# Depthwise convolution of a two-block layer: fewer taps on TensorE, more on VectorE, ScalarE products summed by GpSimd, and a gate sigmoid by exp, log, exp

## The chip, the cores and the metric

The kernel runs on one core of one Trainium2 chip. A core has five engines with queues of their own: TensorE (PE in the profile; its weight loads are PEld), VectorE (DVE), ScalarE (ACT), GpSimd (POOL) and SyncE (SP), which here issues the DMAs. They wait for one another through semaphores. The metric is the device time of one execution in microseconds (us), as the median of several runs. All data is float32.

## The reference

Two blocks work on 512 tokens of width 1024. The first (convolution, latent attention and retention mixers) and the last part (16 experts, whose weights of some 554 MB are read from HBM) are not touched. The second block begins like this, cut to what matters:

```python
h = rms_norm_2(x, norm1_g)
z = h @ w_in                                  # 3*512 attention columns, then 2*512 convolution columns
q = rope(rms_norm_2(heads(z[..., 0:A]), q_norm_g), positions)      # same for k
attn = ...                                    # dilated attention over q, k, v
a, b = z[..., c0:c0 + 512], z[..., c0 + 512:c0 + 1024]
u = a * sigmoid(b)                            # the gate
u = depthwise_conv(u, dw_w, taps=31, pad=15) + dw_b
u = layer_norm(u, ln_g, ln_b)                 # over the 512 channels
conv = silu(u)
x = x + concatenate([attn, conv]) @ w_out
x = x + expert_choice_moe(rms_norm_2(x, norm2_g), ...)
```

Tap number s of the convolution multiplies the gated sequence, shifted by s tokens, with one weight per channel. The 31 products are summed.

## The kernel before

Everything in SBUF is carved out of one tensor, `arena`, and PSUM is `PS` with eight banks; so these names stand in the profile, and lines tell the pieces apart. The order of work on each engine is written by hand, engine by engine, and runs strictly in that order. Semaphores join the engines.

The place in question is the start of the second block. The channels of the convolution lie on partitions, in four blocks of 128 channels, each with 512 tokens. For block j TensorE projects the gate input b (`conv_in2(j, 0, ...)`) and then a (`conv_in2(j, 1, ...)`), each 8 matmuls of 512 columns, which stand in the trace as 16 records at line L1462. PSUM banks 0 to 3 take them in turn, so `conv_in2(2, ...)` waits until gate 0 is done (semaphore `cu_done` at 1), and `conv_in2(3, ...)` until gate 1 is. Then:

- ScalarE writes exp(-b) into `SCB` (L724, `b_exp`).
- VectorE's `silu` adds 1 (L928), takes the reciprocal (L930) and multiplies with a out of PSUM (L932) into `CU2` (`cu_done`).
- The 31 taps are split three ways. The first 16 (`SH * NPE`, SH = 4 and NPE = 4) are TensorE's: SyncE spreads shifted copies of `CU2` over partitions (`spread(b)`, 16 DMAs a block, L408), and `conv(b)` multiplies them with small diagonal weights in 16 matmuls with 32-column weights (L1824, 32 records). The next 12 (`DVT`) are VectorE's, in `taps(b)`: one TENSOR_SCALAR with the bias (L1201) and 11 SCALAR_TENSOR_TENSOR (L1205), each of them `CA = CU2_shifted * w + CA`, with both tensors in SBUF. The last 3 are GpSimd's, each a TENSOR_SCALAR into `LA` (L537) and a TENSOR_TENSOR that adds it to `CA` (L539), after VectorE's taps of the block (`dtap_done`); then `tap_done`.
- VectorE adds TensorE's part out of PSUM (L1259, `cv_done`), and the layer norm follows.

VectorE's order is: gate 0, taps(0), gate 1, taps(1), gate 2, taps(2), gate 3, then the first round of the attention's q and k (`for i in range(2 * NT)`), and taps(3) inside round 0. A round is: TENSOR_REDUCE of the squares (L1237), a refined reciprocal root (L858 to L863), scaling out of PSUM (L1244), and the rotation (L1249 to L1253, `zr_ready`). Rounds 0 to 3 end with L1259.

TensorE's order after the eight projections is: z(0), conv(0), z(1), turn_z(0), conv(1), z(2), turn_z(1), conv(2), z(3), turn_z(2), conv(3), z(4), turn_z(3), the mean of the layer norm, and so on to z(11). z(i) is a projection of 8 matmuls (L1462), turn_z(i) four transposes of round i (L1810), which wait for `zr_ready`. conv(0), conv(1), turn_z(0) and turn_z(1) wait for `cu_done` at 4 as well, because they write to banks that the gates read.

After z(11) comes the attention. When it is done, ScalarE's last copy (L788, `yt2_evac`) releases SyncE to load the experts' weights. A ring of buffers is filled and refilled as TensorE uses it, and the experts run to the end.

Of the kernel before, what the change touches and what calls it, by code (L numbers as in the profile page):

```python
# [28 lines left out]
ALU = mybir.AluOpType  # L29
ACT = mybir.ActivationFunctionType  # L30
# [5 lines left out]
S = 512  # L36
# [12 lines left out]
TAPS, PAD = 31, 15  # L49
SH, CG_W = 4, 32  # L50
NQ = 8
NPE = 4
DVT = SH * (NQ - 1 - NPE)
VTAPS = SH * (NQ - NPE) - 1
CW = S + SH * NQ
RW = S + SH * (NQ - 1)

E, CAP, FF = 16, 64, 2816
FH = FF // 2
# [22 lines left out]
PRE_AT = XOFF + NT * D  # L82
# [72 lines left out]
def build(nc, x, meta, wd, w_uq, w_ukv, w_router, w1, w3, w2, prm, ident_d, tab_d, iota_d, mask_d, out):  # L155
    with ExitStack() as ctx:
        A = ctx.enter_context(nc.sbuf_tensor("arena", [P, TOTAL], F32))
        PS = ctx.enter_context(nc.psum_tensor("PS", [P, 8, 512], F32))
# [148 lines left out]
        kT_psum qT_evac kT_evac e_psum e_free rr_ready rrT_psum rrT_evac sil_exp sil_one sil_sig f_psum cc_evac cx_done cz_done  # L307
        conv_y rs_psum ret_s ro_psum ro_sq ro_ms ro_v ro_exp yr_ready rv_evac s_psum nm_ready p_done pt_psum
        pt_evac ptm_evac ps_ready pv_psum yo_free op_psum xo_done
        dwd_ready dtap_done tap_done conv_psum f2_psum b_exp cu_done z_psum z_sq z_ms z_rs z_free zr_ready zT_psum zT_evac v_evac s2_psum nm2_ready  # L310
        p2_done pt2_psum pt2_evA pv2_psum ps2_ready yt2_evac cv_done ln_sum mean_psum cen_done lsq_done
        var_psum lv_ready lrs_done ly_ready y2_done op2_psum xo2_done h2n_ready h2T_psum h2T_ready lg_psum
        lg_sub lg_exp aff_ready ab_ready abT_psum cnt_done rank_done gates_ready sel_ready aux_ready gx_psum idg_psum idg_ready xt_ready xT_psum xe_ready s1_done hh_done
# [1 line left out]
        s = {n: sem(n) for n in names}  # L315
# [160 lines left out]
        @block.gpsimd  # L476
        def _(gp):
            own = Own(gp, s["gp_own"])
            gp.memset(ones, 1.0)
            gp.memset(eps, EPS)  # L480
            gp.memset(stat, 1.0)
            gp.memset(rstd, 1.0)
            gp.memset(var, 1.0)
            gp.memset(ms[0], 1.0)
            gp.memset(ms[1], 1.0)
            gp.memset(KR, 0.0).then_inc(s["gp_ready"], 1)

            gp.wait_ge(s["tab_in"], 112)
            gp.wait_ge(s["cst_in"], 16)
            gp.wait_ge(s["prm_in"], 16)  # L490
            qs = QH ** -0.5

            def gain(name, n, t):
                return prm_c(name, 0, n).unsqueeze(1).to_broadcast([P, t, n])

            gp.tensor_tensor(rq_a, mcc[:, 0:4, :], gain("qr", 32, 4), ALU.mult)
            gp.tensor_tensor(rq_b, mss[:, 0:4, :], gain("qrs", 32, 4), ALU.mult)
            gp.tensor_tensor(rk_a, mcc, gain("kr", 32, 5), ALU.mult)
            gp.tensor_tensor(rk_b, mss, gain("krs", 32, 5), ALU.mult)
# [12 lines left out]
            own(gp.tensor_scalar(tq_b, tq_b, HD ** -0.5, None, ALU.mult))  # L512
            own.settle()
            gp.memset(LN_ONES, 1.0 / S)
            gp.memset(CU2[:, :, 0:PAD], 0.0)
            gp.memset(CU2[:, :, PAD + S:CW], 0.0).then_inc(s["gp_ready"], 1)
            for b in range(4):
                if b == 2:
                    gp.wait_ge(s["ut_psum"], 5 + NT)
                w = prm_c("dw", b * NQ * SH, NPE * SH).unsqueeze(2).to_broadcast([P, NPE * SH, CG_W])  # L520
                pat = prm_c("pat", 0, CG_W).unsqueeze(1).to_broadcast([P, NPE * SH, CG_W])
                gp.tensor_tensor(DWD[b][:, 0:NPE * SH * CG_W].rearrange("p (n c) -> p n c", c=CG_W), w, pat, ALU.mult).then_inc(s["dwd_ready"], 1)

            def add_blocks(src, ready):
                for j in range(1, 4):
                    gp.wait_ge(s[ready], j + 1)
                    i = gp.tensor_tensor(LA, src[:, 0, :] if j == 1 else LA, src[:, j, :], ALU.add)
                    if j < 3:
                        own(i)
                        own.settle()  # L530
                i.then_inc(s["ln_sum"], 1)

            for b in range(4):
                gp.wait_ge(s["dtap_done"], b + 1)
                for j in range(DVT, VTAPS):
                    at = SH * NPE + j
                    own(gp.tensor_scalar(LA, CU2[:, b, at:at + S], prm_c("dwt", VTAPS * b + j), None, ALU.mult))  # L537
                    own.settle()
                    i = gp.tensor_tensor(CA[:, b, :], CA[:, b, :], LA, ALU.add)  # L539
                    if j < VTAPS - 1:  # L540
                        own(i)
                        own.settle()
                i.then_inc(s["tap_done"], 1)
                gp.wait_ge(s["tap_done"], b + 1)

            add_blocks(CA, "cv_done")
            gp.wait_ge(s["mean_psum"], 1)
            add_blocks(LSQ, "lsq_done")

        @block.scalar  # L550
        def _(act):
            own = Own(act, s["act_own"])
# [10 lines left out]
            for t in range(5):  # L563
                _, n = toks(t)
# [147 lines left out]
            for k, t in enumerate(TURNS):  # L712
# [4 lines left out]
                own.settle()  # L717
                rsqrt_seed(rstd[:, t:t + 1], stat[:, t:t + 1], 1.0 / D).then_inc(s["ustat"], 1)

            for j in range(4):  # L720
                act.wait_ge(s["f2_psum"], 2 * j + 1)
                if j >= 2:
                    act.wait_ge(s["cu_done"], j - 1)
                act.activation(SCB[j % 2], PS[:, (2 * j) % 4, :], ACT.Exp, scale=-1.0).then_inc(s["b_exp"], 1)  # L724


            def zT_out(i):
# [122 lines left out]
        def _(dve):  # L850
            own = Own(dve, s["dve_own"])
# [29 lines left out]
            for t in range(6):  # L881
                if t < 5:
                    _, n = toks(t)
# [3 lines left out]
                if t >= 1:  # L887
                    c, n = toks(t - 1)
# [33 lines left out]
            own(dve.tensor_tensor(KRT, KR, rk_a, ALU.mult))  # L922
            own.settle()
            own(dve.tensor_tensor(KRG, KRQ, KRT, ALU.add))

            def silu(e, z, dst):

                own(dve.tensor_scalar(e, e, 1.0, None, ALU.add))  # L928
                own.settle()
                own(dve.reciprocal(e, e))  # L930
                own.settle()
                return dve.tensor_tensor(dst, e, z, ALU.mult)  # L932
# [260 lines left out]
            rowT_out(NT - 1)  # L1193

            dve.wait_ge(s["gp_ready"], 3)
            def taps(b):

                dve.wait_ge(s["cu_done"], b + 1)
                dve.wait_ge(s["gp_ready"], 3)
                at = SH * NPE  # L1200
                i = dve.tensor_scalar(CA[:, b, :], CU2[:, b, at:at + S], prm_c("dwt", VTAPS * b), prm_c("dwb", b), ALU.mult, ALU.add)  # L1201
                for j in range(1, DVT):
                    own(i)
                    own.settle()
                    i = dve.scalar_tensor_tensor(CA[:, b, :], CU2[:, b, at + j:at + j + S], prm_c("dwt", VTAPS * b + j), CA[:, b, :], ALU.mult, ALU.add)  # L1205
                i.then_inc(s["dtap_done"], 1)

            for j in range(4):
                dve.wait_ge(s["b_exp"], j + 1)
                dve.wait_ge(s["f2_psum"], 2 * j + 2)  # L1210
                silu(SCB[j % 2], PS[:, (2 * j + 1) % 4, :], CU2[:, j, PAD:PAD + S]).then_inc(s["cu_done"], 1)
                if j < 3:
                    taps(j)

            def ln_affine(j):
                dve.wait_ge(s["cen_done"], 4)
# [14 lines left out]
            for i in range(2 * NT):  # L1231
# [19 lines left out]
                own(dve.tensor_tensor(t2[:, :, 32:64], xn[:, :, 0:32], rows(tb[:, t, 32:64], H2), ALU.mult))  # L1251
                own.settle()
                dve.tensor_tensor(t1, t1, t2, ALU.add).then_inc(s["zr_ready"], 1)  # L1253
                if i == 0:
                    taps(3)
                if i < 4:
                    dve.wait_ge(s["tap_done"], i + 1)
                    dve.wait_ge(s["conv_psum"], i + 1)
# [942 lines left out]
```

## Time and profile before

| | us |
|---|---|
| median of three runs | 1906.71 |
| lowest and highest | 1904.84 and 1906.79 |
| the profiled execution, its span from first to last instruction | 1904.8 |

| engine | busy us | share of the span |
|---|---|---|
| TensorE matmuls | 1745.2 | 92% |
| VectorE | 550.8 | 29% |
| ScalarE | 224.1 | 12% |
| GpSimd | 56.1 | 3% |

The shares are means over stages. The stretch of the change, about 363 to 440 us, is 4% of the span, and in it VectorE is busy nearly all the time. The chain that ended last is half DMA (weights of the experts, from about 813 us on), and before that mostly TensorE. A row such as `415.91 3.64 PE L1824 ... [2.41 <-DVE arena L932]` reads: start, duration, engine, line, operation, and in brackets the idle time of the engine before it and what ended it. A small `x` is a count of records.

### The profile page before, as it was taken

The page shows a single profiled execution, that of the slowest core. Times are in us where ns is not written, and L with a number is a line of the kernel's source. Part 1 is how long each engine was busy: PE and PEld are TensorE (multiplying, and loading weights), DVE is VectorE, ACT ScalarE, POOL GpSimd, SP SyncE. Part 2 cuts the span into 40 slices and gives each one's busy share as a digit, 9 for nine tenths or more (in the row PEclk, how much of TensorE's full clock was granted, in tenths as well). Part 3 has the DMA queues.
Part 4 walks back from the last instruction along what each step waited for, and adds up shares of the span by engine and source line. Part 5 has one row for each costly group of instructions (what it writes and reads, how often), then busy time and mean ns, then how long its engine had stood idle before and what let it go on. Part 6 is the DMA issues. An engine that isn't in the chain of part 4 may idle for free.

```text
span 1904.8 us, 20203 instructions
## 1 busy us (share of the span) xinstructions
PE 1745.2 (92%) x8202; PEld 774.4 (41%) x8202; DVE 550.8 (29%) x1479; ACT 224.1 (12%) x439; POOL 56.1 (3%) x61
## 2 busy tenths in 40 slices
PE   9999999999999999998988889898898988989888
PEld 8544575544465433332333323333333333323332
DVE  2343373496552322211212022121221112211111
ACT  2331151002471200000000000000000000000000
POOL 0000001053000000000000000000000000000000
PEclk9999999999999999999999999999999999999999
DMA  7102110261207699999999999999999999999998
GB/s 253 52 5 89 45 45 1 90 178 48 88 2 333 267 408 430 430 431 430 431 430 431 430 431 431 431 430 431 431 430 431 431 431 429 431 429 431 431 427 342
DMA packets 56579, 598.55 MB, mean 314 GB/s; under 512 B 6920, under 2 KB 16264, under 8 KB 30424
## 3 DMA queue, kind: packets, MB, share of 16 engines
q1 hardware_dynamic: 56536, 597.96, 75.1%
q8 instruction: 29, 0.48, 0.1%
q14 instruction: 14, 0.11, 0.0%
HBM read 591.42 MB, written 2.10 MB: 312 GB/s over the span
## 4 chain that ended last, share of the span: by engine, by line
DMA 50%; PE 42%; DVE 6%; ACT 1%; issue 1%; DVEq 0%; SPq 0%; ACTq 0%
DMA arena<-in_w 49%; PE PS L1462 10%; PE PS L2016 9%; PE PS L2068 6%; PE PS L1895 3%; PE PS L1731 3%; DVE arena L1205 2%; PE PS L1650 2%; PE PS L1647 2%; ACT arena L777 1%; PE PS L1636 1%; DVE arena L930 1%; PE PS L2083 1%; PE PS L1974 1%; PE PS L1530 1%
## 5 line engine op out<-in xcount | busy, mean ns | idle before, releaser
L2016 PE MATMUL PS<-arena 128*64 128x512 f32 (+1 forms) x3072 | 623.6, 560 | 102.6 <-DMA arena<-in_w 102.6
L2016 PEld LDWEIGHTS PS<-arena 128*64 128x64 f32 x3072 | 213.3, 137 | 507.1 <-issue 364.5
L2068 PE MATMUL PS<-arena 128*64 128x512 f32 x1408 | 320.6, 594 | 24.6 <-DMA arena<-in_w 12.4
L1462 PE MATMUL PS<-arena 128*128 128x512 f32 (+7 forms) x720 | 258.3, 516 | 0.5 <-DMA arena<-in_w_in 0.5
L2068 PEld LDWEIGHTS PS<-arena 128*64 128x64 f32 x1408 | 117.2, 137 | 218.3 <-issue 171.3
L1462 PEld LDWEIGHTS PS<-arena 128*128 128x128 f32 (+1 forms) x720 | 129.3, 187 | 119.5 <-issue 105.5
L1340 DVE TENSOR_SCALAR_CACHE_REDUCE arena<-PS,arena 128x128 f32<-128x128 f32 (+2 forms) x160 | 61.2, 428 | 271.2 <-PE PS L1933 271.2
L1431 DVE TENSOR_TENSOR arena<-arena,PS 128x1408 f32<-128x1408 f32 x16 | 25.9, 1621 | 333.8 <-PE PS L2016 333.8
L833 ACT ACTIVATE arena<-PS 128x1408 f32<-128x1408 f32 x16 | 21.5, 1344 | 733.3 <-PE PS L2016 733.3
L1440 DVE COPY arena<-PS 128x512 f32<-128x512 f32 x16 | 11.1, 692 | 326.2 <-PE PS L2068 326.2
L2083 PE MATMUL PS<-arena 64*128 64x512 f32 x256 | 75.6, 625 | 8.7 <-DVE arena L1423 8.0
L1449 DVE TENSOR_TENSOR arena<-arena,PS 128x512 f32<-128x512 f32 x126 | 76.8, 682 | 20.6 <-PE PS L2083 20.6
L827 ACT ACTIVATE arena<-PS 128x512 f32<-128x512 f32 (+1 forms) x17 | 9.7, 572 | 420.7 <-PE PS L1974 420.7
L1974 PE MATMUL PS<-arena 128*64 128x512 f32 (+1 forms) x272 | 57.7, 567 | 0.5 <-DVE arena L1366 0.5
L1895 PE MATMUL PS<-arena 128*128 128x512 f32 x128 | 57.4, 595 | 0.0
L1731 PE MATMUL PS<-arena 128*128 128x512 f32 x128 | 56.4, 593 | 0.0
L2083 PEld LDWEIGHTS PS<-arena 64*128 64x128 f32 x256 | 30.7, 185 | 42.5 <-DVE arena L1449 24.4
L1205 DVE SCALAR_TENSOR_TENSOR arena<-arena 128x512 f32<-128x512 f32 x44 | 36.4, 826 | 1.6
L1731 PEld LDWEIGHTS PS<-arena 128*128 128x128 f32 x128 | 23.7, 190 | 27.0 <-issue 27.0
L1895 PEld LDWEIGHTS PS<-arena 128*128 128x128 f32 x128 | 23.3, 190 | 24.6 <-issue 24.6
L1974 PEld LDWEIGHTS PS<-arena 128*64 128x64 f32 x272 | 19.9, 137 | 32.5 <-issue 31.9
L1436 DVE COPY arena<-PS 128x896 f32<-128x896 f32 x16 | 17.5, 1092 | 44.5 <-PE PS L2049 44.5
(265 smaller groups left out, 1208.5 us busy)
## 6 DMA issues: line engine op xcount, KB each, us to landing
arena<-in_w SPq DMA_DIRECT2D x181, 2816.0 KB, 34.3
arena<-in_w SPq DMA_DIRECT2D x20, 1408.0 KB, 11.6
arena<-in_w_in SPq DMA_DIRECT2D x6, 2048.0 KB, 8.4
arena<-in_w_in SPq DMA_DIRECT2D x8, 1024.0 KB, 6.6
arena<-in_w_out SPq DMA_DIRECT2D x4, 2048.0 KB, 7.9
arena<-arena SPq DMA_DIRECT2D x64, 67.5 KB, 2.5
arena<-in_tab SPq DMA_DIRECT2D x1, 2304.0 KB
arena<-in_x SPq DMA_DIRECT2D x4, 512.0 KB, 6.6
```

What stands on the lines that cost most here:

```text
L1205: i = dve.scalar_tensor_tensor(CA[:, b, :], CU2[:, b, at + j:at + j + S], prm_c("dwt", VTAPS * b + j), CA[:, b, :], ALU.mult, ALU.add)
L1340: return dve.tensor_scalar(into[:, 0:c1 - c0], PS[:, bank, c0:c1], value[:, t, :], None, op, ALU.add, accum_out=CNT[:, t, c:c + 1])
L1449: dve.tensor_tensor(xs, xs, PS[:, b, :], ALU.add).then_inc(s["sc_add"], 1)
L1462: i = pe.matmul(dst, lhs(k), rhs(k), start=k == 0, stop=k == KD - 1)
L1647: i = pe.matmul(PS[:, 2 + 2 * (n % 2) + h, 0:LH], wg[:, k, blk:blk + P], UT[:, k, META - 2 + h * LH:META - 2 + (h + 1) * LH], start=k == 0 ...
L1650: i = pe.matmul(PS[:, n + 2, :], wg[:, k, blk:blk + P], UTX[:, k, :], start=k == 0, stop=k == KD - 1)
L1731: i = pe.matmul(PS[:, out_bank(q), :], YT[:, k, t * P:(t + 1) * P] if k < 6 else SRZ[:, (k - 6) * 512 + t * P:(k - 6) * 512 + (t + 1) * P] ...
L1895: ins = pe.matmul(PS[:, (i - 1) % 4 if i else 7, :], YT2[:, k, t * P:(t + 1) * P], wg[:, k, :], start=k == 0, stop=k == KD - 1)
L1974: i = pe.matmul(PS[64 * f:64 * f + 64, 7 - a, 0:w], SEL[:, t, :], H2N[:, t, f * 512 + a * w:f * 512 + (a + 1) * w], start=t == 0, stop=t = ...
L2016: i = pe.matmul(PS[64 * f:64 * f + 64, bank + c0 // 512, 0:w], XE[:, k, :], slot[:, f * FH + c0:f * FH + c0 + w], start=n % KD == 0, stop= ...
L2068: ins = pe.matmul(PS[64 * d:64 * d + 64, 6, :], HT[:, j, 64 * f:64 * f + 64], W2R[:, f, j, d * 512:(d + 1) * 512], start=f == 0 and j == 0 ...
L2083: pe.matmul(PS[:, b, :], G[64 * d:64 * d + 64, t * P:(t + 1) * P], YE[64 * d:64 * d + 64, :], start=fresh, stop=True, skip_group_check=las ...
```

## The change

Four things are changed.

1. `NPE` is 2 instead of 4, so TensorE has 8 taps: conv(b) has 8 matmuls instead of 16, and each spread DMA carries 516 columns instead of 540.
2. `DVT` is 14 instead of 12. VectorE's taps of a block are cut in two halves of 7, with the addition of the next gate between them; and taps(3) stands ahead of round 0 of q and k instead of inside it.
3. The last 9 taps are products on ScalarE (`tap_products`, ACT.Copy with a scale per channel) into a ring of 7 buffers `TP`. GpSimd adds them: 8 TENSOR_TENSOR that build the sum of 9 products in `LA`, beside VectorE's taps, and one that adds `LA` to `CA` after `dtap_done`.
4. The gate's sigmoid: VectorE's reciprocal goes; ScalarE takes log and exp(-...) instead. VectorE keeps an addition (`glu_one`, with a limit of 1e18) and the product with PSUM (`glu_out`).

```diff
-NPE = 4
-DVT = SH * (NQ - 1 - NPE)
+NPE = 2
+DVT = 14
...
-RW = S + SH * (NQ - 1)
+RW = S + SH * (NPE - 1)
...
+        TP = [A[:, PRE_AT + S * i:PRE_AT + S * (i + 1)] for i in range(5)] + [LV, LY]
...
+        TAPS_IN = VTAPS - DVT
...
             for b in range(4):
+                for n in range(TAPS_IN * b + 1, TAPS_IN * (b + 1)):
+                    gp.wait_ge(s["tap_in"], n + 1)
+                    if n == TAPS_IN * b + 1:
+                        gp.tensor_tensor(LA, TP[(n - 1) % len(TP)], TP[n % len(TP)], ALU.add).then_inc(s["tap_used"], 2)
+                    else:
+                        gp.wait_ge(s["tap_used"], n)
+                        gp.tensor_tensor(LA, LA, TP[n % len(TP)], ALU.add).then_inc(s["tap_used"], 1)
+                gp.wait_ge(s["tap_used"], TAPS_IN * (b + 1))
                 gp.wait_ge(s["dtap_done"], b + 1)
-                for j in range(DVT, VTAPS):
-                    at = SH * NPE + j
-                    own(gp.tensor_scalar(LA, CU2[:, b, at:at + S], prm_c("dwt", VTAPS * b + j), None, ALU.mult))
-                    own.settle()
-                    i = gp.tensor_tensor(CA[:, b, :], CA[:, b, :], LA, ALU.add)
-                    if j < VTAPS - 1:
-                        own(i)
-                        own.settle()
-                i.then_inc(s["tap_done"], 1)
+                gp.tensor_tensor(CA[:, b, :], CA[:, b, :], LA, ALU.add).then_inc(s["tap_done"], 1)
...
+            def tap_products(b):
+
+                act.wait_ge(s["cu_done"], b + 1)
+                act.wait_ge(s["gp_ready"], 3)
+                for n in range(TAPS_IN * b, TAPS_IN * (b + 1)):
+                    j = DVT + n % TAPS_IN
+                    if n >= len(TP):
+                        act.wait_ge(s["tap_used"], n - len(TP) + 1)
+                    act.activation(TP[n % len(TP)], CU2[:, b, SH * NPE + j:SH * NPE + j + S], ACT.Copy,
+                                   scale=prm_c("dwt", VTAPS * b + j)).then_inc(s["tap_in"], 1)
+
             for j in range(4):
                 act.wait_ge(s["f2_psum"], 2 * j + 1)
                 if j >= 2:
                     act.wait_ge(s["cu_done"], j - 1)
                 act.activation(SCB[j % 2], PS[:, (2 * j) % 4, :], ACT.Exp, scale=-1.0).then_inc(s["b_exp"], 1)
+                act.wait_ge(s["b_one"], j + 1)
+                own(act.activation(SCB[j % 2], SCB[j % 2], ACT.Ln))
+                own.settle()
+                act.activation(SCB[j % 2], SCB[j % 2], ACT.Exp, scale=-1.0).then_inc(s["b_sig"], 1)
+                tap_products(j)
...
+            glu_one(0)
+            glu_out(0)
+            for j in range(1, 4):
+                taps(j - 1, 0, DVT // 2)
+                glu_one(j)
+                taps(j - 1, DVT // 2, DVT)
+                glu_out(j)
+            taps(3, 0, DVT)
```

VectorE from the gate of block 2 to the first instructions of round 0, before (L928, L930 and L932 are the gate, L1201 and L1205 taps, L1237 and L858 round 0):

```order
346 L928 TENSOR_SCALAR arena<-arena 128x512 [waits f2_psum,b_exp]
347 L930 RECIPROCAL arena<-arena 128x512 [waits dve_own]
348 L932 TENSOR_TENSOR arena<-arena,PS 128x512 [waits dve_own]
349 L1201 TENSOR_SCALAR arena<-arena 128x512 [waits gp_ready,cu_done]
350 L1205 SCALAR_TENSOR_TENSOR arena<-arena 128x512 [waits dve_own] x11
351 L928 TENSOR_SCALAR arena<-arena 128x512 [waits f2_psum,b_exp]
352 L930 RECIPROCAL arena<-arena 128x512 [waits dve_own]
353 L932 TENSOR_TENSOR arena<-arena,PS 128x512 [waits dve_own]
354 L1237 TENSOR_REDUCE arena<-arena 128x8 [waits z_sq]
355 L858 TENSOR_SCALAR arena<-arena 128x8 [waits z_ms,z_rs]
```

The same place of VectorE in the changed kernel (L1227 is `glu_one`, L1233 `glu_out`, L1214 and L1217 taps, L1266 and L877 round 0):

```order
347 L1233 TENSOR_TENSOR arena<-arena,PS 128x512 [waits f2_psum,b_sig]
348 L1214 TENSOR_SCALAR arena<-arena 128x512 [waits gp_ready,cu_done]
349 L1217 SCALAR_TENSOR_TENSOR arena<-arena 128x512 [waits dve_own] x6
350 L1227 TENSOR_SCALAR arena<-arena 128x512 [waits b_exp]
351 L1217 SCALAR_TENSOR_TENSOR arena<-arena 128x512 [waits dve_own] x7
352 L1233 TENSOR_TENSOR arena<-arena,PS 128x512 [waits f2_psum,b_sig]
353 L1214 TENSOR_SCALAR arena<-arena 128x512 [waits gp_ready,cu_done]
354 L1217 SCALAR_TENSOR_TENSOR arena<-arena 128x512 [waits dve_own] x13
355 L1266 TENSOR_REDUCE arena<-arena 128x8 [waits z_sq]
356 L877 TENSOR_SCALAR arena<-arena 128x8 [waits z_ms,z_rs]
```

Before, round 0 follows the last gate directly. Now the 14 taps of block 3 stand between them, and the addition of each gate lies in the middle of the taps of the block before.

GpSimd at blocks 0 and 1, before:

```order
33 L537 TENSOR_SCALAR arena<-arena 128x512 [waits dtap_done]
34 L539 TENSOR_TENSOR arena<-arena 128x512 [waits gp_own]
35 L537 TENSOR_SCALAR arena<-arena 128x512 [waits gp_own]
36 L539 TENSOR_TENSOR arena<-arena 128x512 [waits gp_own]
37 L537 TENSOR_SCALAR arena<-arena 128x512 [waits gp_own]
38 L539 TENSOR_TENSOR arena<-arena 128x512 [waits gp_own]
39 L537 TENSOR_SCALAR arena<-arena 128x512 [waits dtap_done,tap_done]
```

GpSimd at blocks 0 and 1 in the changed kernel:

```order
33 L540 TENSOR_TENSOR arena<-arena 128x512 [waits tap_in]
34 L543 TENSOR_TENSOR arena<-arena 128x512 [waits tap_used,tap_in] x7
35 L546 TENSOR_TENSOR arena<-arena 128x512 [waits dtap_done,tap_used]
36 L540 TENSOR_TENSOR arena<-arena 128x512 [waits tap_in,tap_done]
37 L543 TENSOR_TENSOR arena<-arena 128x512 [waits tap_used,tap_in] x7
```

GpSimd's work of a block is no longer 3 + 3 instructions behind VectorE's taps but 8 that wait only for ScalarE's products, and 1 that waits for VectorE's taps.

## Rows read from the trace of the kernel before

**Rows 1.** The page, part 4: the chain that ended last, by engine.
```profile
DMA 50%; PE 42%; DVE 6%; ACT 1%; issue 1%; DVEq 0%; SPq 0%; ACTq 0%
```

**Rows 2.** Timeline of PE: start, us, engine, line, operation, count, [idle before, releaser].
```profile
356.53 56.97 PE L1462 MATMUL PS<-arena 128*128 128x384 f32 x160
415.91 3.64 PE L1824 MATMUL PS<-arena 128*32 128x512 f32 x32 [2.41 <-DVE arena L932]
...
439.46 0.66 PE L1810 MATMUL PS<-arena 128*128 128x128 f32 x4 [1.78 <-DVE arena L1253]
```

**Rows 3.** Busy time in stretches: PE, PEld, DVE, ACT, POOL, granted clock, DMA share, GB/s.
```profile
440.00:508.00 68.00, 68.00 (x228) 29.91 (x228) 41.02 (x87) 21.60 (x45) 8.75 (x7) 1.00 0.17 63
508.00:571.00 63.00, 60.74 (x460) 35.96 (x460) 36.38 (x112) 41.55 (x84) 0.00 (x0) 1.00 0.10 35
```

**Rows 4.** What SP's DMA queue waited for, 340 to 720 us.
```profile
SPq L463 <- ACT arena L788: 56.2, 1, 56.2
```

**Rows 5.** Timeline of DVE: gate 0, then round 0.
```profile
365.57 0.43 DVE L928 TENSOR_SCALAR arena<-arena 128x512 f32<-128x512 f32 x1 [7.54 <-PE PS L1462]
366.03 3.35 DVE L930 RECIPROCAL arena<-arena 128x512 f32<-128x512 f32 x1
369.42 0.69 DVE L932 TENSOR_TENSOR arena<-arena,PS 128x512 f32<-128x512 f32 x1
...
415.68 0.68 DVE L1237 TENSOR_REDUCE arena<-arena 128x8 f32<-128x512 f32 x1
...
421.48 0.69 DVE L1253 TENSOR_TENSOR arena<-arena 128x512 f32<-128x512 f32 x1
```

**Rows 6.** The chain that ended last, single pieces: start, us, what.
```profile
370.14 0.56 DVE arena L1201
...
370.72 0.76 DVE arena L1205
...
384.57 1.12 DVE arena L1201
...
385.71 1.07 DVE arena L1205
...
387.59 1.65 DVE arena L1205
...
404.17 1.65 DVE arena L1205
```

**Rows 7.** Timeline of POOL (columns as in rows 2).
```profile
384.12 1.27 POOL L539 TENSOR_TENSOR arena<-arena 128x512 f32<-128x512 f32 x1
...
387.19 1.50 POOL L539 TENSOR_TENSOR arena<-arena 128x512 f32<-128x512 f32 x1
...
403.77 1.49 POOL L539 TENSOR_TENSOR arena<-arena 128x512 f32<-128x512 f32 x1
```

**Rows 8.** Timeline of ACT (columns as in rows 2).
```profile
363.68 0.60 ACT L724 ACTIVATE arena<-PS 128x512 f32<-128x512 f32 x1 [11.26 <-PE PS L1462]
...
399.80 0.60 ACT L724 ACTIVATE arena<-PS 128x512 f32<-128x512 f32 x1 [13.13 <-PE PS L1462]
...
467.92 2.42 ACT L746 ACTIVATE arena<-arena 128x512 f32<-128x512 f32 x4 [3.67 <-DVE arena L1264]
...
483.39 0.63 ACT L749 ACTIVATE arena<-arena 128x512 f32<-128x512 f32 x1 [3.68 <-DVE arena L1267]
```

**Rows 9.** Timeline of SP's DMA issues: `spread(2)` and `spread(3)`.
```profile
407.13 21.37 SPq L408 DMA_DIRECT2D arena<-arena  x32
```

**Rows 10.** Stretches with PE's busy time, records, granted clock, DMA share, GB/s.
```profile
49.00:50.00 1.00, 1.00 (x5) 0.74 0.13 49
50.00:51.00 1.00, 1.00 (x4) 0.50 0.02 8
51.00:52.00 1.00, 1.00 (x4) 0.50 0.00 0
52.00:53.00 1.00, 1.00 (x3) 0.55 0.00 0
```

More of the change, by code:

```diff
@@ L309, in build @@
         pt_evac ptm_evac ps_ready pv_psum yo_free op_psum xo_done
-        dwd_ready dtap_done tap_done conv_psum f2_psum b_exp cu_done z_psum z_sq z_ms z_rs z_free zr_ready zT_psum zT_evac v_evac s2_psum nm2_ready
+        dwd_ready dtap_done tap_in tap_used tap_done conv_psum f2_psum b_exp b_one b_sig cu_done z_psum z_sq z_ms z_rs z_free zr_ready zT_psum zT_evac v_evac s2_psum nm2_ready
         p2_done pt2_psum pt2_evA pv2_psum ps2_ready yt2_evac cv_done ln_sum mean_psum cen_done lsq_done
@@ L924, in _ @@
             own(dve.tensor_tensor(KRG, KRQ, KRT, ALU.add))
[L926 to L932, printed above, removed]
             def reduce_heads(t):
@@ L1195, in _, with taps, glu_one, glu_out @@
             dve.wait_ge(s["gp_ready"], 3)
-            def taps(b):
-                dve.wait_ge(s["cu_done"], b + 1)
-                dve.wait_ge(s["gp_ready"], 3)
+            def taps(b, j0, j1):
                 at = SH * NPE
[L1201 to L1208, printed above, removed]
+                for j in range(j0, j1):
+                    if j == 0:
+                        dve.wait_ge(s["cu_done"], b + 1)
+                        dve.wait_ge(s["gp_ready"], 3)
+                        i = dve.tensor_scalar(CA[:, b, :], CU2[:, b, at:at + S], prm_c("dwt", VTAPS * b), prm_c("dwb", b), ALU.mult, ALU.add)
+                    else:
+                        own.settle()
+                        i = dve.scalar_tensor_tensor(CA[:, b, :], CU2[:, b, at + j:at + j + S], prm_c("dwt", VTAPS * b + j), CA[:, b, :],
+                                                     ALU.mult, ALU.add)
+                    if j < DVT - 1:
+                        own(i)
+                    else:
+                        i.then_inc(s["dtap_done"], 1)
+            def glu_one(j):
                 dve.wait_ge(s["b_exp"], j + 1)
+                dve.tensor_scalar(SCB[j % 2], SCB[j % 2], 1.0e18, 1.0, ALU.min, ALU.add).then_inc(s["b_one"], 1)
+            def glu_out(j):
+                dve.wait_ge(s["b_sig"], j + 1)
                 dve.wait_ge(s["f2_psum"], 2 * j + 2)
-                silu(SCB[j % 2], PS[:, (2 * j + 1) % 4, :], CU2[:, j, PAD:PAD + S]).then_inc(s["cu_done"], 1)
-                if j < 3:
-                    taps(j)
+                dve.tensor_tensor(CU2[:, j, PAD:PAD + S], SCB[j % 2], PS[:, (2 * j + 1) % 4, :], ALU.mult).then_inc(s["cu_done"], 1)
+            glu_one(0)
[6 more added lines that the diff above has]
+            taps(3, 0, DVT)
             def ln_affine(j):
@@ L1253, in _ @@
                 dve.tensor_tensor(t1, t1, t2, ALU.add).then_inc(s["zr_ready"], 1)
-                if i == 0:
-                    taps(3)
                 if i < 4:
```

## The prediction

> **What bounds the kernel now.** I read the chain that ended last first: half of it is DMA, 42% TensorE, 6% VectorE [rows 1]. The DMA half is the experts' weights. They can't start earlier than the attention's end: SyncE's queue waits 56.2 us for ScalarE's last copy [rows 4]. So whatever moves the end of the second block's front moves the loads and the end by as much. Next I read the stretches behind the place of the change: from 440 to 508 us TensorE is busy all 68 us, and in the attention for 60.7 of 63 [rows 3]. Nothing there absorbs a shift. So the time at which TensorE gets through to turn_z(1), 439.46 us, decides, and how much TensorE still has to do behind it.
>
> Up to 413.50 TensorE runs without a wait (356.53 + 56.97). Then come two short ones for VectorE: 2.41 us for the last gate ahead of conv(0), and 1.78 us for round 1 ahead of turn_z(1) [rows 2]. TensorE and VectorE are nearly level here. A slower VectorE shows at once.
>
> **What the change takes from VectorE and TensorE if nothing disturbs.** A gate was 0.43 + 3.35 + 0.69 us with its gaps, 365.57 to 370.11, 4.55 us [rows 5]. It is now an addition (0.43 + 0.03) and a product (0.69 + 0.03): 1.18 us. The taps of a block were 0.56 + 11 x 0.785 us (0.755 and a gap of 0.03 for each L1205) [rows 6]; now 0.58 + 13 x 0.785 = 10.8. Together 12.0 us a block. TensorE brings a block every 13.73 us (13.13 + 0.60 from one exp to the next) [rows 8], so VectorE would even wait. On TensorE conv(b) falls from 3.57 to 1.79 us (3.64 with its tail [rows 2], and half of the matmuls); conv(2) and conv(3) stand behind turn_z(1), so 3.6 us go there.
>
> **What costs nothing.** ScalarE's log and exp are 0.63 us each [rows 8], a chain of 1.3 us; for blocks 1 to 3 it lies under the second 7 taps. Its 9 products a block cost about 0.6 each (four SBUF squares took 2.42 [rows 8]), 5.4 us under VectorE's block. The next gate's exp now queues behind them, and the eighth and ninth product behind GpSimd's first adds (7 buffers). That is over some 5.5 us after the gate, and is wanted 9.7 us after it. If this cover went, each us more than 4 would delay a gate. SyncE: 32 spread DMAs took 21.37 us [rows 9], 0.67 each, and their count stays. spread(3) waits for gate 3, so it issues for 10.7 us after it, while conv(3) comes some 40 us after it. It is hidden.
>
> **What disturbs: GpSimd's adds against VectorE's taps.** This decides the case. Before, most of the taps ran while GpSimd stood still, at 0.76. Where GpSimd adds (L539, two SBUF inputs, 1.27 us alone), they meet. An add requested at 387.19, while a tap runs until 387.57, ends at 388.69: 1.50 instead of 1.27, and 1.12 after the tap's end. The tap that starts at 387.59 takes 1.65 and ends at 389.24, 0.55 after the add's end. The same pair stands at 403.77 (add, 1.49, to 405.26) and 404.17 (tap, 1.65, to 405.82) [rows 6, 7]. Likewise L1201 at 384.57 takes 1.12 instead of 0.56 and ends 0.3 after the add of 384.12 [rows 6, 7]. So they take turns, and neither overtakes: a pair costs 1.12 + 0.55 = 1.67 us, and VectorE gets one tap in 1.67 instead of 0.785 us, 0.885 more. The trace has no two adds in a row beside taps, so that each of a series costs this is the step that I assume.
>
> Before, GpSimd had 3 adds and 3 multiplications a block, most of them under the reciprocal and the PSUM product, which show no stretch. Now it has 8 adds a block that start 1.2 us after the gate and queue up against taps. VectorE's block is then 12.0 + 8 x 0.885 + 0.36 (the ninth add, which holds up the next block's first tap) = 19.4 us instead of 13.73.
>
> The Trainium skill says this too (SBUF — State Buffer, section "SBUF: two separate sides"): the port pair that VectorE and GpSimd share is an exclusive lock, which a VectorE instruction with two SBUF inputs takes only against a GpSimd one that reads SBUF, and it is held for the whole instruction. The trace agrees on the turns, but its stretches are shorter than both whole durations; the rule taken literally is a rival below.
>
> **The sum, on the profiled execution.**
> - Gate 0: exp from 363.68 [rows 8], 0.60 + addition 0.43 + log 0.63 + exp 0.63 + product 0.69 and gaps: done at 366.8 (370.11 before).
> - Gate 3: 366.8 + 3 x 19.4 = 425.0 (415.77 before). TensorE waits from 413.5; conv(0) and z(1), 1.8 and 7.0 (half of 13.73, and a start), are done at 433.9.
> - taps(3) now stand ahead of round 0: 10.8 + 7.1 + 0.3 = 18.2, so 443.2. Round 0 takes 6.5 (415.68 to 422.17 [rows 5]): 449.7. TensorE has been idle for some 16 us.
> - turn_z(0) 0.66, conv(1) 1.8, z(2) 7.1: turn_z(1) at 459.2. Round 1, about 6 to 8 us behind round 0, is ready by then.
> - 459.2 - 439.5 = 19.7; less 3.6 of conv(2) and conv(3): **16.1 us later**.
> - The clock. Before, TensorE is granted 1.00 throughout this stretch and never waits over 2.41 us in it. It falls once in the front, behind a run of one-column matmuls: 0.74, 0.50, 0.50, 0.55 in four successive us [rows 10], so 0.52 + 1 + 1 + 0.9 = 3.4 us at 1.2 instead of 2.4 GHz, which is 1.7 us of work lost. No row shows what 16 idle us do. The bounds are 0 and 9.6 (turn_z(0), conv(1) and z(2), 9.6 us of work, all at half speed). I take 1.7, what the one fall in the rows cost until full speed was back. The Trainium skill (TensorE: Matmul & The Clock Gate, "Part 1: The HAM clock gate") says that the throttled clock is the default and activity releases it; by it the fall is sure, without it the sum is 1.7 lower.
>
> 16.1 + 1.7 = **17.8 us**. The profiled execution's 1904.8 become 1922.6; it is the lowest of the three runs and 1.9 below their median, so the median becomes **1924.5**.
>
> **The rivals.**
> 1. *No lock to speak of* (faster). For it: most taps of before run at 0.76. Against: both places where an add meets a tap. With a block of 12.0 us TensorE sets the pace: its last projection ends at 406.7 (399.80 + 6.87, half of 13.73), gate 3 at 407.4, taps(3) at 418.2, round 0 at 424.7, turn_z(1) at 434.2, 5.3 earlier, and 3.6 of convolution: 8.9 faster, **1897.8**. It decides below an extra of 0.38 us a tap met: taps(3) end at 366.8 + 3 x 12.3 + 11.1 + 32c = 414.8 + 32c, and 427.1 is the break-even without a fall of the clock.
> 2. *Cheaper turns.* A tap beside GpSimd's multiplication takes 1.07 (385.71 [rows 6]), only 0.31 more. If a series of adds lies between that and 0.885, at 0.6, taps(3) end at 434.0, 6.9 late, with the clock 8.6: **1915.3**.
> 3. *Dearer turns, whole instructions.* A pair costs 0.755 + 1.27 and gaps, so c is about 1.24: taps(3) end at 454.5, 27.4 late, with the clock 29.1: **1936**. Against it are the ends 0.55 and 1.12 after the other's. The rule of the Trainium skill above, read literally, gives this time.
>
> **How the numbers follow.** Forecast 0.62; rival 1, 0.10; rival 2, 0.14; rival 3, 0.10; 0.04 for a c near the break-even. The forecast's own width comes from the clock (-1.7 to +3) and from whether 7 or 9 turns a block are met (3.5 us a turn in all four blocks), 1918 to 1931. The range 1912 to 1934 takes in rival 2 and most of what lies towards rival 3. Within 0.2% (3.8 us, about what a measurement tells from no change) is 0.04, faster 0.10, slower 0.86.
>
> **What would show it.** Right: taps at L1217 of which more than half take about 1.67 us with their gap, GpSimd's L543 some 1.5 or more; `glu_out` of block 3 at 425; TensorE idle for 11 us before conv(0) and for 16 before turn_z(0), with a granted clock near 0.5 behind; all rows after it moved by one amount. Wrong: taps at 0.76 throughout, or ScalarE's exp of a gate later than 9 us after the gate before, or adds that wait for products. Then the lock or the hidden parts were read wrongly.

## The result: 0.9% slower, and the profile after

| | us |
|---|---|
| changed kernel, median of 4 runs | 1922.65 (1921.76 to 1923.71) |
| kernel before, median of 4 runs | 1906.39 (1904.84 to 1906.79) |
| ratio, 95% interval | 1.0088 (1.0076 to 1.0101) |
| span of the profiled execution, changed and before | 1920.0 and 1904.8 |

16.3 us slower; 17.8 were forecast. Timeline of PE in the changed kernel, in the stretch that rows 2 show of before (L1489 is before's L1462, L1851 is conv(b), L1837 is turn_z(i)):

```profile
356.36 56.97 PE L1489 MATMUL PS<-arena 128*128 128x384 f32 x160
424.82 3.41 PE L1851 MATMUL PS<-arena 128*32 128x512 f32 x16 [11.50 <-DVE arena L1233]
428.16 7.13 PE L1489 MATMUL PS<-arena 128*128 128x512 f32 x16
447.93 1.12 PE L1837 MATMUL PS<-arena 128*128 128x128 f32 x4 [12.63 <-DVE arena L1282]
448.97 3.28 PE L1851 MATMUL PS<-arena 128*32 128x512 f32 x16
452.18 7.13 PE L1489 MATMUL PS<-arena 128*128 128x512 f32 x16
459.15 0.60 PE L1837 MATMUL PS<-arena 128*128 128x128 f32 x4
459.69 1.92 PE L1851 MATMUL PS<-arena 128*32 128x512 f32 x16
```

The first row is that of before, 0.17 us earlier. Then TensorE waits 11.50 us for the last gate (2.41 before [rows 2]) and 12.63 us for round 0. turn_z(1) starts at 459.15 instead of 439.46, 19.7 us late, and conv(2) and conv(3) take 1.85 us each from there instead of 3.57. That leaves 16.2, and that much later the experts' loads are released too. Timelines of SP's queue, before and changed (the first loads of the experts):

```profile
572.58 1.30 SPq L463 DMA_DIRECT2D arena<-in_w  x3
```

```profile
588.77 1.45 SPq L466 DMA_DIRECT2D arena<-in_w  x3
```

VectorE in the changed kernel, single pieces of the chain that ended last, from gate 0 (L1233) over taps(0) (L1214, L1217) and the addition of gate 1 (L1227) to gate 1:

```profile
365.99 0.70 DVE arena L1233
...
366.71 0.56 DVE arena L1214
...
367.30 0.76 DVE arena L1217
...
368.08 0.76 DVE arena L1217
...
368.87 1.66 DVE arena L1217
...
370.56 1.66 DVE arena L1217
...
375.55 1.41 DVE arena L1227
376.96 1.69 DVE arena L1217
...
382.02 0.76 DVE arena L1217
...
385.05 0.69 DVE arena L1233
```

Two taps run at 0.76 us, before GpSimd has its first two products. Then they take 1.66 with a gap of 0.02, until the eighth add is done, and the last ones 0.76 again. The addition of gate 1, with one SBUF tensor as its input, is stretched as well: 1.41 us, and 0.43 alone. A gate follows the last in 19.1 to 19.5 us; TensorE would need 13.73. The groups of part 5 of the changed kernel's page that make up the pairs (columns: busy us, mean ns):

```profile
L1217 DVE SCALAR_TENSOR_TENSOR arena<-arena 128x512 f32<-128x512 f32 x52 | 66.1, 1271 | 1.7
...
L543 POOL TENSOR_TENSOR arena<-arena 128x512 f32<-128x512 f32 x28 | 42.3, 1512 | 4.4 <-POOL arena L543 0.5
```

52 taps at 0.752 would be 39.1 us; they take 66.1.

### The profile page after: what moved, and what is told of

Its sections match the earlier page's. It is cut to its first block, busy times and chain, and to the rows that moved or that the text cites. A ratio compares the mean times of both kernels' runs of the same rounds, so it can differ in the third digit from the quotient of the medians.

```text
span 1920.0 us, 20173 instructions
## 1 busy us (share of the span) xinstructions
PE 1741.3 (91%) x8138; PEld 772.5 (40%) x8138; DVE 563.8 (29%) x1483; ACT 251.0 (13%) x483; POOL 71.9 (4%) x73
## 4 chain that ended last, share of the span: by engine, by line
DMA 49%; PE 42%; DVE 6%; ACT 2%; issue 1%; DVEq 0%; SPq 0%; ACTq 0%
DMA arena<-in_w 49%; PE PS L1489 10%; PE PS L2043 9%; PE PS L2095 6%; DVE arena L1217 3%; PE PS L1922 3%; PE PS L1758 3%; PE PS L1677 2%; PE PS L1674 1%; ACT arena L796 1%; PE PS L1663 1%; PE PS L2110 1%; PE PS L2001 1%; PE PS L1557 1%; PE PS L1735 0%
## 5 line engine op out<-in xcount | busy, mean ns | idle before, releaser
L1489 PE MATMUL PS<-arena 128*128 128x512 f32 (+7 forms) x720 | 258.3, 516 | 0.6 <-DMA arena<-in_w_in 0.6
L1489 PEld LDWEIGHTS PS<-arena 128*128 128x128 f32 (+1 forms) x720 | 129.2, 187 | 120.7 <-issue 106.7
L1217 DVE SCALAR_TENSOR_TENSOR arena<-arena 128x512 f32<-128x512 f32 x52 | 66.1, 1271 | 1.7
L543 POOL TENSOR_TENSOR arena<-arena 128x512 f32<-128x512 f32 x28 | 42.3, 1512 | 4.4 <-POOL arena L543 0.5
```

Of the source, the lines that this page charges most:

```text
L543: gp.tensor_tensor(LA, LA, TP[n % len(TP)], ALU.add).then_inc(s["tap_used"], 1)
L1489: i = pe.matmul(dst, lhs(k), rhs(k), start=k == 0, stop=k == KD - 1)
```

## The experiments

The theory is that of the prediction: an add of GpSimd and a tap of VectorE with two SBUF inputs take turns on something that both need. The first two runs take that condition away from either side, the third one changes the add's length.

**Taps accumulated in PSUM (e1_psum_acc).**

```diff
+                    acc = PS[:, 6 + b % 2, :]
+                    dst = acc if j < DVT - 1 else CA[:, b, :]
...
-                        i = dve.tensor_scalar(CA[:, b, :], CU2[:, b, at:at + S], prm_c("dwt", VTAPS * b), prm_c("dwb", b), ALU.mult, ALU.add)
+                        i = dve.tensor_scalar(dst, CU2[:, b, at:at + S], prm_c("dwt", VTAPS * b), prm_c("dwb", b), ALU.mult, ALU.add)
...
-                        i = dve.scalar_tensor_tensor(CA[:, b, :], CU2[:, b, at + j:at + j + S], prm_c("dwt", VTAPS * b + j), CA[:, b, :],
+                        i = dve.scalar_tensor_tensor(dst, CU2[:, b, at + j:at + j + S], prm_c("dwt", VTAPS * b + j), acc,
                                                      ALU.mult, ALU.add)
```

> The changed kernel with one difference: VectorE's taps of a block accumulate in a PSUM bank (6 or 7, free at that time), and only the last one writes CA in SBUF. Each tap then has one SBUF input instead of two; the count of instructions on every engine stays. Theory (an add of GpSimd and a tap with two SBUF inputs take turns): taps at 0.69 to 0.79 us throughout, GpSimd's adds at 1.27, TensorE sets the pace at 13.73 us a block, gate 3 near 407.4, turn_z(1) near 433, so 433 - 439.5 - 3.5 = 10 us under the kernel before: 1896.5 (1894 to 1899). Rival (the taps are stretched by something else that runs beside them, such as ScalarE's products reading the same CU2): taps stay near 1.6 us and the time stays at 1920 to 1924.

Measured: 1898.78 us, ratio to before 0.9958 (0.9942 to 0.9975): 24 us under the changed kernel, from moving one operand, the accumulator. Timelines of DVE and POOL of this kernel, taps(1) and the adds beside them:

```profile
381.21 4.71 DVE L1219 SCALAR_TENSOR_TENSOR PS<-arena,PS 128x512 f32<-128x512 f32 x6
386.85 0.82 DVE L1229 TENSOR_SCALAR arena<-arena 128x512 f32<-128x512 f32 x1 [0.92 <-ACT arena L738]
387.59 4.70 DVE L1219 SCALAR_TENSOR_TENSOR PS<-arena,PS 128x512 f32<-128x512 f32 x6
392.33 0.75 DVE L1219 SCALAR_TENSOR_TENSOR arena<-arena,PS 128x512 f32<-128x512 f32 x1
```

```profile
381.87 1.27 POOL L540 TENSOR_TENSOR arena<-arena 128x512 f32<-128x512 f32 x1 [0.72 <-ACT arena L731]
383.28 5.51 POOL L543 TENSOR_TENSOR arena<-arena 128x512 f32<-128x512 f32 x4
389.28 4.09 POOL L543 TENSOR_TENSOR arena<-arena 128x512 f32<-128x512 f32 x3 [0.48 <-POOL arena L543]
```

Six taps in 4.7 us are 0.79 each, with adds at 1.27 beside nearly all of them. The last tap of the block, at 392.33, reads the accumulator from PSUM but writes to SBUF, and it too takes 0.75 beside an add (the last one runs to 393.37); so it is the second SBUF input that counts for a tap, not where it writes. Among VectorE's instructions for the gates and taps only the gate's addition, SBUF to SBUF, is still held up (0.82 here, 0.43 alone). ScalarE's products run as before, so they stretch nothing. VectorE even waits for TensorE's projections now. The time was 2 us over the expected 1896.5: TensorE idled 2.19 us ahead of turn_z(0), the granted clock was 0.55 from 425 to 428 us, and conv(1) took 3.58 us instead of 1.92.

**Without the adds (e2_no_adds).**

```diff
                     else:
                         gp.wait_ge(s["tap_used"], n)
-                        gp.tensor_tensor(LA, LA, TP[n % len(TP)], ALU.add).then_inc(s["tap_used"], 1)
+                        gp.memset(LN_ONES[:, 0:1], 1.0 / S).then_inc(s["tap_used"], 1)
```

> The changed kernel without 7 of GpSimd's 8 adds beside the taps (a one-column memset stands in their place; the sum of products is left out but for two). All 9 products of ScalarE stay. Theory: one meeting of 0.9 us a block is left, which hides under TensorE's 13.73 us a block; 1896.5 (1894 to 1899), with taps at 0.755 but for one or two a block. Rival (ScalarE's products or the semaphores stretch the taps): time stays at 1918 to 1924.

This leaves out seven of the eight adds of a block; a write of one column takes the place of each. Measured: 1895.53 us, ratio 0.9946 (0.9929 to 0.9962). The taps keep both SBUF inputs, and 13 of them in a row take 11.10 us, 0.85 each with the one add that is left, where the changed kernel's take 17.30. So each side's part in the meeting is needed. The meetings are more than the whole of the loss: without them the same split of the taps is 8 us (e1_psum_acc) and 11 us (here) faster than before.

**Adds of half the width (e6_half_adds).**

```diff
-                        gp.tensor_tensor(LA, LA, TP[n % len(TP)], ALU.add).then_inc(s["tap_used"], 1)
+                        gp.tensor_tensor(LA[:, 0:256], LA[:, 0:256], TP[n % len(TP)][:, 0:256], ALU.add).then_inc(s["tap_used"], 1)
```

(and the first and the last add of a block likewise)

> The changed kernel with GpSimd's adds over 256 of the 512 columns (the other half of the sum is left out). The number of meetings stays at 8 a block. Theory (a meeting costs the add's own length): an add in turn takes about 0.58 instead of 1.12, a pair 1.13 instead of 1.67, 0.35 more than a tap alone; VectorE's block 15.0 us, gate 3 near 411.6, taps(3) end near 425.5, round 0 near 430.5, TensorE idle for 8 us before it with a fall of the clock (2 us), turn_z(1) near 442: 1905.5 (1903 to 1909). Rival (a fixed price for each meeting, whatever the width): 1920 to 1923. Rival (under some width nothing is lost): 1896.

Measured: 1903.22 us, ratio 0.9987 (0.9978 to 0.9997). Timelines of POOL and DVE of this kernel, the adds of block 0 and taps(3) in one piece:

```profile
369.97 7.54 POOL L543 TENSOR_TENSOR arena<-arena 128x256 f32<-128x256 f32 x7
```

```profile
411.73 12.98 DVE L1217 SCALAR_TENSOR_TENSOR arena<-arena 128x512 f32<-128x512 f32 x13
```

Seven adds in 7.54 us are turns of 1.1 us instead of 1.67. Gates follow at 14.6 to 14.7 us, where 15.0 were expected. The price of a meeting is no fixed sum: it follows the add's length. 13 taps undisturbed take 10.20 us (e3_taps3_back, next), so the eight adds cost 0.35 us each here (12.98 - 10.20) and 0.89 in the changed kernel (17.30 - 10.20). That is 0.54 less, for an add that is 0.54 shorter alone (0.73 and 1.27). And a version with half the add's length is already on the good side of the break-even that the prediction put at 0.38 us a tap.

**taps(3) back in round 0 (e3_taps3_back).**

```diff
-            taps(3, 0, DVT)
...
+                if i == 0:
+                    taps(3, 0, DVT)
                 if i < 4:
                     dve.wait_ge(s["tap_done"], i + 1)
```

> The changed kernel with taps(3) put back inside round 0 of q and k, where it stood before. Theory: gate 3 stays at 424.7; round 0 can only start when ScalarE has squared z(0), which is queued behind its 9 products, at about 431, and GpSimd adds meanwhile without a tap beside it. Round 0 ends near 436.5, taps(3), mostly undisturbed, near 447.5, round 1 near 453.5; turn_z(1) there instead of 459.2: 1917 (1915 to 1919.5). Rival (the place of taps(3) costs nothing, the meetings alone do): within 1 us of the changed kernel, 1922. Rival (the place costs all 11 us of taps): 1911.

Measured: 1919.85 us, ratio to before 1.0070 (1.0053 to 1.0087); 2.8 us under the changed kernel, where 5.7 were expected. The direction is right, the size isn't. Timeline of DVE in round 0 of this kernel:

```profile
431.02 0.69 DVE L1265 TENSOR_REDUCE arena<-arena 128x8 f32<-128x512 f32 x1 [6.18 <-ACT arena L757]
432.32 1.02 DVE L877 TENSOR_SCALAR arena<-arena 128x8 f32<-128x8 f32 x1 [0.61 <-ACT arena L561]
...
433.65 1.12 DVE L882 SCALAR_TENSOR_TENSOR arena<-arena 128x8 f32<-128x8 f32 x1
...
436.62 1.48 DVE L1278 TENSOR_TENSOR arena<-arena 128x256 f32<-128x256 f32 x1
```

Instructions of 8 columns, 0.17 us alone, wait for the add beside them (1.02 at 432.32, 1.12 at 433.65): round 0 takes 8.1 us instead of 4.8. taps(3) behind it are undisturbed (13 in 10.20 us). TensorE now idles three times, and the clock falls each time: turn_z(0) and turn_z(1) take 1.12, conv(1) 2.78 and conv(2) 3.31 us. So the place of taps(3) costs something in the changed kernel, but moving them moves the meetings from long instructions to short ones.

**The gate alone (e4_gate_only).** The kernel before with ScalarE's log and exp, `glu_one` and `glu_out` as in the diff of the change, and its own taps (`DVT` 12, cut in 6 and 6):

```diff
-                silu(SCB[j % 2], PS[:, (2 * j + 1) % 4, :], CU2[:, j, PAD:PAD + S]).then_inc(s["cu_done"], 1)
-                if j < 3:
-                    taps(j)
+            glu_one(0)
+            glu_out(0)
+            for j in range(1, 4):
+                taps(j - 1, 0, DVT // 2)
+                glu_one(j)
+                taps(j - 1, DVT // 2, DVT)
+                glu_out(j)
```

> The kernel before with the new gate alone: log and exp on ScalarE instead of VectorE's reciprocal, and the addition in the middle of the taps of the block before. Taps stay split as before (16, 12, 3), taps(3) inside round 0. Theory: VectorE's block falls from 15.7 to about 13.5 us (3.35 us less, some given back since GpSimd's six instructions now meet taps instead of the reciprocal), so gate 3 comes at 408 to 409 instead of 415.8; but round 0 waits for z(0) (413.5), conv(0) and z(1) keep TensorE busy to 424, and turn_z(1) waits for round 1 behind taps(3): about 437.6 instead of 439.5. 1904.5 (1903 to 1906). Rival (the late last gate is what costs, so its 7 us are won): 1899.

Measured: 1903.57 us, ratio 0.9986 (0.9977 to 0.9996). The last gate is done at 407.3 instead of 415.8, 8 us earlier, and 2.6 us reach the end. Timeline of DVE of this kernel, last gate and round 0:

```profile
406.64 0.69 DVE L1226 TENSOR_TENSOR arena<-arena,PS 128x512 f32<-128x512 f32 x1
414.06 0.69 DVE L1258 TENSOR_REDUCE arena<-arena 128x8 f32<-128x512 f32 x1 [6.74 <-ACT arena L742]
```

VectorE stands still for 6.74 us until z(0) is projected and squared. The gate was a small gain that the change as a whole gave away.

**The kernel before with taps in PSUM (e8_before_psum).** The edit is that of e1_psum_acc, on the kernel before.

> The kernel before with VectorE's 12 taps of a block accumulated in PSUM, the last one writing CA. Theory: before, only some 2 us a block went into meetings with GpSimd's three adds and three products; without them gate 3 comes near 413 instead of 415.8, but round 0 waits for z(0) at 413.5 and round 1 is still stretched by GpSimd: turn_z(1) near 438.5 instead of 439.5, 1905.5 (1904 to 1906.5). So the lock is a cost that the change brings, not one it inherits. Rival (the whole gain of e1_psum_acc, 24 us, comes from PSUM accumulation as such): 1885 to 1895.

Measured: 1905.12 us, ratio 0.9996 (0.9986 to 1.0006). The median shows no gain, but the trace does: turn_z(1) starts at 437.68 instead of 439.46, 1.8 us earlier, and then the clock falls and conv(2) takes 5.34 us instead of 3.64, which gives 1.7 back. (The profiled execution, 1906.40, is the slowest of ten; the fastest took 1903.68.) So by this trace PSUM accumulation is worth some 2 us where the adds seldom meet taps. The 24 us of e1_psum_acc are the change's own meetings.

**The clock (e5_keep_warm, e5b_keep_warm_short, e5c_keep_warm_close).**

```diff
+            def keep_warm(n):
+
+                for _ in range(n):
+                    pe.matmul(PS[:, 7, 0:256], ident, X[:, 0, 0:256], start=True, stop=True)
...
+                if i == 0:
+                    keep_warm(WARM0)
+                if i == 1:
+                    keep_warm(WARM1)
                 if 1 <= i <= 2 * NT:
                     turn_z(i - 1)
```

> The changed kernel with matmuls of no use in TensorE's two idle stretches: 48 of 256 columns ahead of conv(0) (10.3 us) and 56 ahead of turn_z(0) (12.0 us), on a bank nobody uses then. Theory: the granted clock stays at 1.00, turn_z(0) takes 0.6 and conv(1) 1.9 instead of 1.12 and 3.28, and turn_z(1) comes 2.0 us earlier: 1920.6 (1920 to 1921.5). Rival (these two are slow for another reason than the clock): the time stays at 1922.7, with turn_z(0) and conv(1) as long as before.

Measured: 1939.68 us. This was a wrong filling: 20.88 and 24.34 us of matmuls, twice what was meant, so TensorE was late by itself. Of use is that in the profiled execution, which took 1937.95 us, the granted clock stayed 1.00, and turn_z(0) took 0.60 and conv(1) 1.92 us. Of the four executions two took 1938 us at a mean granted clock of 1.000 and two 1941 to 1942 at 0.998.

> As e5_keep_warm with half as many useless matmuls: the first try filled 20.9 and 24.3 us, since each 256-column matmul is two records of 0.217 us, and held TensorE up itself. Now 24 (10.4 us) ahead of conv(0) and 28 (12.2 us) ahead of turn_z(0). Theory: granted clock 1.00 throughout, turn_z(0) 0.6 and conv(1) 1.9 us, turn_z(1) about 2.0 us earlier than in the changed kernel: 1920.6 (1920 to 1921.5). Rival (slow for another reason than the clock): 1922.7.

Measured: 1920.68 us, which is the expected time, but it is the middle of two pairs: 1918.89 and 1919.01 at a mean granted clock of 0.999, and 1922.34 and 1922.95 at 0.998 and 0.997. The trace is that of 1922.34. In it conv(1) still took 3.37 us, and the addition of gate 0 to turn_z(1) took 94.8 us, as in the changed kernel (94.9). 2.06 us of idleness ahead of turn_z(0) were left. That the clock did not fall in the quicker pair is likely from these figures, but no trace shows it.

> As e5b_keep_warm_short, where the granted clock still fell (0.56 from 449 to 452 us) after an idle stretch of 2.06 us ahead of turn_z(0), with 26 and 32 useless matmuls instead of 24 and 28, so that both idle stretches are under 0.5 us. Theory: granted clock 1.00, turn_z(0) 0.6 and conv(1) 1.9 us as in e5_keep_warm, so that from the first gate's addition to turn_z(1) it is 93.0 us instead of the changed kernel's 94.9; 1920.0 (1919 to 1921.5). Rival (turn_z(0) and conv(1) are slow because they wait for something else): 94.9 and 1922.

Measured: 1919.81 us, ratio to before 1.0072 (1.0054 to 1.0090). Timeline of PE of this kernel:

```profile
433.53 13.98 PE L1834 MATMUL PS<-arena 128*128 128x256 f32 x64
447.84 0.66 PE L1843 MATMUL PS<-arena 128*128 128x128 f32 x4 [0.33 <-DVE arena L1283]
448.42 1.93 PE L1857 MATMUL PS<-arena 128*32 128x512 f32 x16
450.28 7.13 PE L1490 MATMUL PS<-arena 128*128 128x512 f32 x16
457.25 0.60 PE L1843 MATMUL PS<-arena 128*128 128x128 f32 x4
```

From the addition of gate 0, at 364.07, to turn_z(1) it is 93.2 us instead of 94.9. The clock cost 1.8 us of the changed kernel's path. The medians, 1922.65 and 1919.81, lie 2.8 apart, in ranges of 1.4 to 2 us; I go by the traces for this size.

**A version that beats both (e7_psum_split).** e1_psum_acc, with seven of the taps of block 3 ahead of round 0 and seven behind it:

```diff
-            taps(3, 0, DVT)
+            taps(3, 0, DVT // 2)
...
+                if i == 0:
+                    taps(3, DVT // 2, DVT)
                 if i < 4:
                     dve.wait_ge(s["tap_done"], i + 1)
```

> The PSUM version (e1_psum_acc) with the second half of taps(3) moved behind round 0, into the place where VectorE waited for z(0) anyway. Theory: gate 3 at 407.3, 7 taps to 413, round 0 from 414.8 (z(0) squared) to about 421, since some adds of GpSimd still meet its small instructions; turn_z(0) at 422.6 without a wait, so no idle stretch and no fall of the clock before conv(1), which in e1_psum_acc cost 2.2 and 1.7 us; round 1 ends near 433, turn_z(1) near 432 to 433: 3 us under e1_psum_acc, 1895.5 (1894 to 1897.5). Rival (round 1 comes so late that the gain is given back there): 1898 to 1899.

Measured: 1894.76 us (5 runs, 1893.83 to 1895.69), ratio to before 0.9942 (0.9929 to 0.9956), 28 us under the changed kernel. Timeline of PE of this kernel:

```profile
412.26 1.92 PE L1855 MATMUL PS<-arena 128*32 128x512 f32 x16
414.11 7.13 PE L1493 MATMUL PS<-arena 128*128 128x512 f32 x16
421.08 0.60 PE L1841 MATMUL PS<-arena 128*128 128x128 f32 x4
421.62 1.92 PE L1855 MATMUL PS<-arena 128*32 128x512 f32 x16
423.47 7.13 PE L1493 MATMUL PS<-arena 128*128 128x512 f32 x16
431.35 0.66 PE L1841 MATMUL PS<-arena 128*128 128x128 f32 x4 [0.75 <-DVE arena L1284]
```

3 us of the gain over e1_psum_acc lie in this stretch (68.1 us from the addition of gate 0 to turn_z(1), and 71.3 there), as expected; the medians are 4.0 apart. The only wait of TensorE left between the projections and turn_z(1) is 0.75 us. TensorE sets the pace here, and the convolution's 8 taps on it are what a next step could still move.

## Why the prediction was right, point by point

- **The step assumed was right.** Two meetings in the trace of before [rows 6, 7] were taken as the price of each of a series. The series has it: 1.66 us a tap with a gap of 0.02, and 1.53 as the median of GpSimd's adds. The extra is 27.0 us (66.1 - 39.1) over the 30 taps that are stretched, 0.90 each, less 0.01 for the shorter gap; 0.885 was put in.
- **Gate 0 and gate 3:** 366.7 and 424.7, against 366.8 and 425.0.
- **taps(3):** done at 443.1, against 443.2.
- **Round 0 was mis-sized:** it took 4.8 us (443.03 to 447.87), not 6.5. The 6.5 were read from rows 5, where GpSimd's adds of block 2 stretched the round; in the changed kernel GpSimd has only one add then. The row was right and its company was not. This is the 1.8 us by which turn_z(0) came earlier (447.9, not 449.7). Less the 0.2 us that conv(2) and conv(3) gave back too little (3.4, not 3.6), it is the difference between 17.8 and the 16.2 of the front.
- **TensorE's second wait was 12.6 us, not some 16.** 1.8 of that is round 0. The rest is that the clock had fallen in the first wait too, so conv(0) took 3.41 us instead of 1.8 and z(1) ended at 435.3, not 433.9. The prediction had left that out; it cost nothing, since TensorE waited behind it.
- **The clock:** turn_z(0), conv(1) and z(2) took 11.2 us, as the sum had it with 1.7 for the clock. The runs put that price at 1.8. The size is partly luck: it was taken from a fall behind other work [rows 10], and no row showed one behind an idle stretch. But it is no single hit: in the traces of e1_psum_acc, e3_taps3_back, e6_half_adds and e8_before_psum a fall ahead of turn_z(0) or turn_z(1) lengthened the transposes and the convolution behind it by 1.3 to 1.9 us together. In the changed kernel it was granted 0.50 from 440 to 449 us. Columns: PE busy, granted clock, DMA share, GB/s:

```profile
446.00:449.00 3.00, 1.07 (x8) 0.50 0.00 0
449.00:452.00 3.00, 3.00 (x17) 0.54 0.00 0
452.00:455.00 3.00, 3.00 (x11) 1.00 0.00 0
```

- **The covers held.** ScalarE's nine products took 5.6 us a block, and the next exp stood ready 2.7 to 4.1 us before it was wanted (for gate 1 it ended at 372.83 and was read at 375.48), where the prediction had some 4. VectorE never waited for one.
- **Rivals.** No lock (1897.8) is what the kernel does when the meetings are taken away: 1898.8 and 1895.5. Cheaper and dearer turns are excluded by the rows above. The rule of the Trainium skill (SBUF — State Buffer, "SBUF: two separate sides") holds in its condition as far as the taps go, since one PSUM operand ends the lock; its "whole instruction" is shorter here than the recorded durations by 0.15 us for an add (1.12 from the tap's end, 1.27 alone) and 0.2 us for a tap (0.55 and 0.755).
- **From the profiled execution to the median the sum was right for a wrong reason.** The prediction took 1904.8 for the lowest of the three times and added 1.9 to get to their median. But 1904.8 is a span. In every execution that has both on record, the time is 1.7 to 2.0 us over the span (1921.76 and 1920.0 for the changed kernel), so the profiled execution of before took some 1906.6 us. That the two distances are alike is luck.
- **End of the program.** The front is 16.2 us late, the medians differ by 16.3, the profiled spans by 15.2. The two traces show where the 1 us comes back. Timelines of PE, before and changed, at two waits for the experts' weights:

```profile
813.99 4.95 PE L2016 MATMUL PS<-arena 128*64 128x512 f32 x24 [0.71 <-DMA arena<-in_w]
820.69 2.58 PE L2016 MATMUL PS<-arena 128*64 128x512 f32 x12 [1.75 <-DMA arena<-in_w]
```

```profile
819.80 14.39 PE L2043 MATMUL PS<-arena 128*64 128x512 f32 x72
835.76 2.58 PE L2043 MATMUL PS<-arena 128*64 128x512 f32 x12 [1.57 <-DMA arena<-in_w]
```

  The wait of 0.71 us is gone and the next one is 0.2 shorter: the work ahead of them is 16.2 us late and the work behind them 15.1. Whether that is the change or differs from one execution to the next, one trace of each kernel doesn't tell.

## What to carry to other kernels

Work moved from TensorE to VectorE and GpSimd at once is not moved to two engines: where both read two SBUF operands, they take turns, and a pair costs nearly the sum of both (1.67 us here, for 0.76 and 1.27 alone). Look in the trace of before for single meetings and price a series by them; and give VectorE an operand in PSUM if a bank is free (0.79 us a tap beside adds here, instead of 1.68). Take a duration from a place where the neighbours are those that it will have after the change.

## What the runs showed of the hardware that was not expected

- VectorE's shortest instructions (8 columns, 0.17 us) wait for GpSimd's add as well: 1.02 and 1.12 us in e3_taps3_back. Such an instruction loses as much by a meeting as a tap of 0.76 us does, so a chain of small ones loses more than the same time of long ones.
- Two SBUF inputs are not needed to be held up: TENSOR_SCALARs with one SBUF tensor as input wait too. `glu_one` (L1227) took 1.48 us instead of 0.43, and a block's first tap (L1214) 1.07 instead of 0.55 beside the ninth add. The products with PSUM (L1233) kept their 0.69.
- An accumulation in PSUM costs VectorE the same as one in SBUF (0.79 and 0.785 us a tap with the gap); only the first instruction, a TENSOR_SCALAR, was slower into PSUM (0.81 against 0.55).
- The granted clock fell behind short idle stretches of TensorE too: after 2.19 us in e1_psum_acc, 2.06 in e5b_keep_warm_short and 2.33 in e8_before_psum (conv(2) took 5.34 us there instead of 3.64). It stayed at 1.00 after 2.41 us in the kernel before, and after 1.54 in e2_no_adds and 1.34 in e4_gate_only. These are figures of one execution each, and the times of e5b_keep_warm_short suggest that the fall can differ between executions of one kernel. What tells these apart was not tried.
